# Delta rule's sample tile in column and row groups of TensorE, gated norm by quarters of the tokens: one step of a hybrid trunk

**Profiler page.** The page is one execution under the profiler, slowest core; times in us unless marked ns, Lnnn a source line. Parts: engine busy times, 40 slices in busy tenths (PEclk is TensorE's granted clock), DMA queues, the critical chain, the costliest instruction groups (busy, mean ns, idle before and its releaser), DMA issues.

```text
span 1558.6 us, 20161 instructions
## 1 busy us (share of the span) xinstructions
PE 1356.5 (87%) x8054; PEld 1071.1 (69%) x8054; DVE 642.0 (41%) x1110; ACT 352.7 (23%) x443; POOL 162.6 (10%) x271
## 2 busy tenths in 40 slices
PE   6999999999889879964999957998999729999854
PEld 3667767777789846643887846778777528878744
DVE  3667677686433042361111118979111321111106
ACT  3455453332111110040111116221000411111103
POOL 0121121200000002208300020010000020000011
PEclk9999999999899569986999987999999969999986
DMA  8555645951121201145999945469622048999724
GB/s 352 208 201 246 253 189 234 377 231 39 43 68 42 108 28 41 54 176 205 387 365 357 355 152 206 76 144 198 195 97 76 32 162 291 356 355 353 297 111 156
DMA packets 112169, 304.60 MB, mean 195 GB/s; under 512 B 39840, under 2 KB 65696, under 8 KB 88288
## 3 DMA queue, kind: packets, MB, share of 16 engines
q1 hardware_dynamic: 106416, 281.57, 50.8%
q0 software_dynamic: 5680, 22.02, 4.0%
HBM read 240.72 MB, written 62.84 MB: 195 GB/s over the span
## 4 chain that ended last, share of the span: by engine, by line
PE 50%; DMA 5%; DVE 5%; issue 2%; ACT 2%; SPq 2%; POOL 2%; POOLq 0%; DVEq 0%; ACTq 0%
PE acc L1100 16%; PE acc L807 14%; PE acc L1108 8%; PE acc L1258 2%; PE acc L1017 2%; POOL xs L2428 1%; DMA yT<-xs 1%; PE acc L817 1%; PE acc L1335 1%; PE acc L1040 1%; DVE rb L1732 1%; PE acc L826 1%; DMA big<-ys,row_of 1%; PE acc L1054 1%; DVE zT L2176 1%
## 5 line engine op out<-in xcount | busy, mean ns | idle before, releaser
L807 PE MATMUL acc<-hT,ring 128*128 128x288 f32 x1280 | 320.1, 410 | 7.7 <-DVE hT L1743 7.7
L807 PEld LDWEIGHTS acc<-hT,ring 128*128 128x128 f32 x1280 | 242.2, 191 | 91.6 <-issue 27.3
L1100 PEld LDWEIGHTS acc<-zT,ring 128*128 128x128 f32 x2176 | 254.5, 196 | 20.2 <-issue 14.3
L1100 PE MATMUL acc<-zT,ring 128*128 128x128 f32 x2176 | 255.3, 280 | 4.6 <-ACT zT L1420 2.3
L807 PE MATMUL acc<-yT,ring 128*128 128x288 f32 x640 | 160.2, 412 | 2.1 <-DVE yT L2085 2.1
L807 PEld LDWEIGHTS acc<-yT,ring 128*128 128x128 f32 x640 | 122.8, 193 | 41.9 <-issue 5.3
L1108 PE MATMUL acc<-ring,zT 128*128 128x512 f32 x272 | 124.9, 602 | 8.6 <-DVE zT L2176 2.9
L2176 DVE TENSOR_TENSOR zT<-zT,acc 128x256 f32<-128x256 f32 x32 | 13.5, 421 | 250.3 <-ACT zT L1425 250.3
L1108 PEld LDWEIGHTS acc<-ring,zT 128*128 128x128 f32 x272 | 48.9, 190 | 64.3 <-issue 62.1
L2181 DVE COPY yT<-acc 128x1024 f32<-128x1024 f32 x32 | 39.2, 1224 | 124.8 <-PE acc L1108 124.8
L1425 ACT ACTIVATE zT<-acc 128x256 f32<-128x256 f32 x32 | 12.3, 383 | 317.0 <-PE acc L1100 317.0
(11 more groups left out here) (401 smaller groups left out, 1733.3 us busy)
## 6 DMA issues: line engine op xcount, KB each, us to landing
ring<-in_w SPq DMA_DIRECT2D x102, 1024.0 KB, 8.0
ring<-in_w_mod_mix SPq DMA_DIRECT2D x24, 1024.0 KB, 9.7
ring<-in_w_mod_ffn SPq DMA_DIRECT2D x24, 1024.0 KB, 8.0
yT<-xs SPq DMA_DIRECT2D x34, 512.0 KB, 8.2
ring<-in_w_in SPq DMA_DIRECT2D x16, 1024.0 KB, 10.8
ys<-yT SPq DMA_DIRECT2D x32, 512.0 KB, 8.0
xs<-S SPq DMA_DIRECT2D x3, 4096.0 KB, 32.5
ring<-in_glu SPq DMA_DIRECT2D x8, 1024.0 KB, 9.2
```

The costliest lines, as they stand in the source:

```text
L807: mm = pe.matmul(ps[:, b, 0:HT], w[:, k, :], rhs[:, k, HT * b:HT * b + HT], start=(k == 0), stop=(k == KD - 1))
L1100: mm = pe.matmul(acc[:, H_ACC, x, P * f:P * (f + 1)], wv[:, f, k, :], xt[:, k, :], start=(k == 0), stop=(k == KD - 1), skip_group_check=True)
```

**Old kernel.**

| | us |
|---|---|
| median of 3 runs (lowest, highest) | 1564.59 (1564.23, 1565.46) |
| the profiled execution, its own time | 1560.33 |
| its span in the trace | 1558.6 |
| PE busy | 1356.5 (87%), 8054 matmul records |
| DVE, ACT, POOL busy | 642.0, 352.7, 162.6 |
| mean granted TensorE clock | 0.913 |

**Task.**

```python
sol = triangular_solve(a + eye, concat([v_beta, k_beta * exp(g)]))   # u, w
v_new = u_c - w_c @ s
o = qd_c @ s + qk_c @ v_new
s = s * gl_c + swapaxes(kd_c) @ v_new
...
o = rmsnorm(o, o_norm) * silu(z)          # per head, 128 values
out = o.reshape(B, L, GDN_V_DIM) @ w_out
```

**Change tried.** Sample tokens of four sequences are laid at 32-row steps: two halves (`i` = 0, 1) of four sequences (`g`), sequence b = 4i + g at rows 32g to 32g + 7, its eight queries at rows 32g + 8 to 32g + 15 of the key weights, zeros elsewhere. `wT4` becomes two blocks of 128 columns (`wT4_0`, `wT4_1`). In `sample_tile` u comes first (`sva0`, `svb1`: 16 matmuls of 128 columns), then for each half, head and sequence the 32 columns of `wq` are the weights, in column group g, and the state streams (128 columns): the result lies by token, with w S and q S in its rows, so it needs no turning. The result times a padded score matrix with identity rows (`qke8`) gives the outputs. `sample_states` takes for each sequence its own 32 rows, in row group g, with decayed keys padded by zero rows (`kd8`), for two heads at a time, four banks apart; POOL's mask and the extra state buffers are gone, and DVE updates the states where they lie.

The gated norm: the weight on z moves to ACT at the time z is made; DVE multiplies z by the outputs before the norm is known; `osum` sums each quarter of the tokens (144) in its own column group, so the rows are [128, 144]; root and reciprocal run on that; the roots are spread by row groups, two heads at a time; one DVE multiply per head is left, and `w0` waits for heads one by one.

```diff
@@ key_weights
+                for i in range(2):
+                    heads(f"wT4_{i}", lambda h: ur(KBGT, t, n)[:, h, :], lambda h: mt8[i][:, h, :],
+                          flatbuf(f"wT4_{i}", H, P))
@@ sample_tile
+                pe.wait_ge(dve_drained, at("read:vt4"))
+                begin("sva0")
+                begin("svb1")
+                for i in range(2):
+                    for h in range(H):
+                        pe.matmul(out[i][:, h, :], mt8[i][:, h, :], ur(VB, 4, n)[:, h, :], start=(h % 4 == 0),
+                                  stop=False, skip_group_check=True)
+                def from_state(i, h):
+                    for g in range(4):
+                        mm = pe.matmul(out[i][B * g:B * g + B, h, :], wq[i][:, h, B * g:B * g + B],
+                                       s0v[h][:, 4 * i + g, :], start=False, stop=True, skip_group_check=True)
+                pe.wait_ge(q_decayed, at("q4"))
+                pe.wait_ge(s0_in, 16 * 6)
+                for i in range(2):
+                    for h in (0, 1, 2, 4, 5, 6):
+                        from_state(i, h)
+                pe.wait_ge(s0_k3_in, 16)
...
+                pe.wait_ge(s0_q3_in, 16)
+                for i in range(2):
+                    from_state(i, 3).then_inc(acc_full, 1)
+                pe.wait_ge(qke8_in, 16 * NSEQ)
+                begin("oS")
+                for i, done, name in ((0, act_drained, "sva0"), (1, dve_drained, "svb1")):
+                    pe.wait_ge(done, at(f"read:{name}"))
+                    for h in range(H):
+                        mm = pe.matmul(out_o[:, h, B * i:B * i + B], v8[i][:, h, :], qke8[i][:, h, :],
+                                       start=(i == 0 and h == 0), stop=True, skip_group_check=True)
@@ sample_states(h0)
+                for h in (h0, h0 + 1):
                     for b in range(NSEQ):
+                        i, g = b // 4, b % 4
+                        c0, rows = P * (2 * (h - h0) + i), slice(B * g, B * g + B)
+                        mm = pe.matmul(out[:, g, c0:c0 + P], kd8[i][rows, h, :], v8[i][rows, h, :], start=True,
+                                       stop=True, skip_group_check=True)
@@ gated norm and output projection on PE
-                for b in range(2):
-                    mm = pe.matmul(ps[0:H, b, 0:HT], cst[:, MISC, 64 - h:64 - h + H], yT[:, h, HT * b:HT * b + HT],
+                for g in range(4):
+                    mm = pe.matmul(ps[B * g:B * g + B, 0, 0:HT // 2], cst[:, SEL, 64 - h:96 - h],
+                                   yT[:, h, HT // 2 * g:HT // 2 * (g + 1)], start=(h == 0), stop=(h == H - 1),
...
+                        mm = pe.matmul(out[:, g, c0:c0 + HT // 2], head_rows[rows, h, :], rb[rows, 0:HT // 2],
+                                       start=True, stop=True, skip_group_check=True)
...
-            pe.wait_ge(o_normed, at("onorm"))
+                    if m == 0:
+                        pe.wait_ge(dve_drained, at(f"onorm{k}"))
...
+                if m % 2:
+                    sample_states(m - 1)
@@ ACT
+                    act.activation(zT[:, m - QKV, :], zT[:, m - QKV, :], ACT.Copy, scale=onrm[:, 0:1]).then_inc(
...
-            act.wait_ge(at8_stored, 16)
+            drain("sva0", v8[0], flatbuf("sva0", H, P))
+            act.wait_ge(acc_full, filled("svb1"))
+            act.wait_ge(kd8_stored, 16)
             act.activation(yT[:, :, 0:SEQ], hT[:, :, 0:SEQ], ACT.Square).then_inc(
@@ DVE
+                for h in range(H):
+                    dve.tensor_copy(dst[:, h], src[:, h]).then_inc(q_decayed, up(q_decayed, "q4"))
+            tt(zT[:, :, 0:SEQ], zT[:, :, 0:SEQ], hT[:, :, 0:SEQ], ALU.mult).then_inc(o_gated, up(o_gated))
+            dve.tensor_copy(v8[1], flatbuf("svb1", H, P)).then_inc(dve_drained, up(dve_drained, "read:svb1"))
...
+                step(tt(s0v[h], s0v[h], bc(s_decay[:, h, :], 2, P), ALU.mult))
+                dve.wait_ge(acc_full, filled(f"suS{h - h % 2 + 1}"))
...
+            dve.reciprocal(rb[:, 0:HT // 2], rb[:, 0:HT // 2]).then_inc(o_root_ready, 1)
@@ POOL
+            pool.wait_ge(acc_full, filled("vt1"))
+            for v in kd8:
+                pool.memset(v, 0.0).then_inc(kd8_base, 1)
+            pool.wait_ge(acc_full, filled("vt3"))
+            for v in mt8:
+                pool.memset(v, 0.0).then_inc(mt8_base, 1)
```

More of the change, by code:

```diff
@@ L1004, in sample_tile @@
             def sample_tile():
-                t, c0, n = tiles[4]
-                pe.wait_ge(act_drained, at("read:wT4"))
+                n = tiles[4][2]
                 pe.wait_ge(dve_drained, at("read:vt4"))
-                pe.wait_ge(s0_in, 16 * H)
-                pe.wait_ge(q_decayed, at("q4"))
-                begin("vtr")
-                begin("oS")
-                out = both(buf("oS").rearrange("p b c -> p (b c)"))
-                for h in range(H):
-                    for b in range(NSEQ):
-                        pe.matmul(out[:, h, :, LS * b:LS * b + LS], s0v[h][:, b, :], wq[:, h, :, LS * b:LS * b + LS],
-                                  start=(h % 4 == 0 and b == 0), stop=False, skip_group_check=True)
@@ L1019, in sample_tile @@
-                for h in range(H):
-                    mm = pe.matmul(out[:, h, 0, :], ur(VB, t, n)[:, h, :], um(MT, t, n)[:, h, :], start=False,
-                                   stop=True, skip_group_check=True)
-                mm.then_inc(pe_half, up(pe_half, "half:oS"))
-                pe.wait_ge(act_half, at("read half:oS"))
-                vtr = flatbuf("vtr", H, P)[0:n]
-                for h in range(H):
-                    mm = pe.transpose(vtr[:, h, :], vnT[:, h, :], cst[:, IDENT, :])
@@ new lines, in sample_tile @@
+                begin("svb1")
+                out = [flatbuf(name, H, P) for name in ("sva0", "svb1")]
+                for i in range(2):
[6 more added lines that the diff above has]
+                                       s0v[h][:, 4 * i + g, :], start=False, stop=True, skip_group_check=True)
+                    return mm
@@ new lines, in _ @@
+            dve.wait_ge(o_gated, now(o_gated))
+            dve.wait_ge(dve_drained, now(dve_drained))
+            def sample_state(h):
+                step(tt(s0v[h], s0v[h], bc(s_decay[:, h, :], 2, P), ALU.mult))
+                dve.wait_ge(acc_full, filled(f"suS{h - h % 2 + 1}"))
+                state = s0v[h].rearrange("p (i g) n -> p g i n", g=4)
+                c0 = 2 * P * (h % 2)
+                su = pair(f"suS{h - h % 2}")[:, :, c0:c0 + 2 * P].rearrange("p g (i n) -> p g i n", i=2)
+                tt(state, state, su, ALU.add).then_inc(
+                    dve_drained, up(dve_drained, f"snew{h}", *[f"read:suS{h - j}" for j in range(2) if h % 2]))
@@ L2403, in _ @@
             pool.wait_ge(m32_ready, 1)
-            pool.memset(um(MT, 4, TS), 0.0).then_inc(backgrounds_ready, 1)
+            for i in range(2):
+                pool.tensor_copy(qke8[i], bc(cst[:, SEL, 0:B], 1, H)).then_inc(qke8_base, 1)
             pool.wait_ge(acc_full, filled("p29"))
```

223 lines of the change are left out of this document (123 added, 100 removed).

**Effect.** The edit saved 3.5% of the run time.

The changed kernel takes 1510.41 us (median of four executions, 1505.48 to 1513.33) against 1565.03 of the kernel before: a ratio of 0.9651, 95% interval 0.9626 to 0.9676, 54.6 us less.

What follows compares the result with a forecast made beforehand. PE, nearly alone in the chain from `o3` to `suS7`, was taken as the bound. Savings of 47.1 + 11.1 = 58.2 took the profiled 1560.33 to 1502.1; the median 4.3 higher made it 1506 us, range 1498 to 1520.

Steps and rivals of the forecast that it cites:

- tail: Behind `w0` to the end of `suS7`: seven projections of 7.96 plus state steps, 59.9 us instead of 71.0, 11.1 saved.
- Ahead of `o3`: Before the end of `o3`: larger `wT4` costs 1.7 us more; late `mt8` loads and ACT's z copies stay hidden.
- State products: Sample tile: u 3.6 us, then 64 column-group matmuls at 0.065, together 7.8; head 3's load hidden.
- Outputs: Sample tile's 16 output matmuls: 5.0 us, between 3.9 at full and 7.4 at half clock, ending at 13.9.
- Norm: Gated norm: sums 4.7 us at half clock, root and reciprocal 2.0, spread paced by DVE's 0.75 a head.
- State steps: 64 matmuls in four row groups between projections: 0.065 us each, 4.2 in all; bounds 0.24 and 0.06.
- The sum: Whole kernel: 47.1 us saved up to `w0` plus 11.1 behind it, 58.2 in all.
- Everything behind `norm_sums(1)` as long as before: Sign that the forecast is right: stages after the edited stretch keep their length.
- half clock from `o3` to `w0`: Rival: products 15.6 instead of 7.8, outputs 7.4 instead of 5.0, 10.2 us more, 1517; chance 7%.
- serial row groups: Rival: 32-row groups run one after another in state steps and spread, 11 to 20 us more, about 1522; chance 8%.
- half clock through the tail: Rival: clock 0.50 in `w0`, projections and state steps, 65.3 us more, 1572, slower; chance 2%.
- loads that are not hidden: Rival: `mt8`, head 3 or `kd8` late, some us of the 58 come back, inside the range; no own chance.

Runs made afterwards that it cites:

- run 3: Changed kernel with 48 of the 64 state-product matmuls issued one column group after another; median 1512.33 us, stretch from `o3` to `suS7` 101.2.
- Run 4: Changed kernel with the gated norm's sums, root and spread as before the change, gate product still ahead; median 1524.74 us, stretch from `o3` to `suS7` 114.4.
- run 5: Changed kernel plus three unread matmuls ahead of the wait for the squares and three behind the sums; median 1506.37 us, stretch from `o3` to `suS7` 91.7.
- run 2: Changed kernel with each head pair's 16 state-step matmuls issued one row group after another; median 1515.04 us, stretch from `o3` to `suS7` 101.2.
- run 6: Changed kernel plus unread matmuls: two in the wait for `sva0`'s drain, two behind the outputs, three behind the sums; median 1508.06 us, stretch 92.2.

**Why the prediction was right.**

Forecast 1506 (1498 to 1520), measured 1510.4. By its own steps, in us from the end of `o3`:

| step ends | forecast | measured |
|---|---|---|
| `wT4`, more than before | 1.7 | 1.8 |
| state products | 7.8 | 7.5 |
| outputs | 13.9 | 12.3 |
| squares | 15.3 | 13.7 |
| sums | 20.0 | 17.8 |
| root and reciprocal | 22.0 | 19.5 |
| spread (`w0` starts) | 27.9 | 25.5 |
| `w0` | 38.6 | 35.2 |
| tail | 59.9 | 59.4 |

- *Ahead of `o3`.* `wT4` starts without a wait, so `mt8`'s loads were hidden as costed. Of ACT's waits there the smallest was 1.3 us, not 2.6, and a copy took 0.78, not under 0.75; it still fits, and the delta rule starts at 407.9, before at 408.5. From the start of the delta rule to `wT4` the changed kernel took 3.0 us longer than the first profile of before. That is scatter: this part lies between 89.4 and 93.8 in the four profiles of before and between 89.2 and 93.7 in the ten of the changed kernel and its variants.
- *State products.* The price of column groups from the S5 layer held (0.058 against 0.065), and head 3's load was hidden. Overlap is the smaller part of the 23.8 us gained here: issued in turn at the 0.162 of run 3 the 64 would take 10.4, so it is worth 6.7. Most of the rest is the clock: eight matmuls with 128-column weights took 3.69 at half and 1.94 at full clock, so by an estimate from these the 16-column stream would have taken some 14.5 instead of 27.5 at full clock. Why the clock held for these shapes and not for that stream is open; no run separates it.
- *Outputs.* Taken at 5.0 between ends of 3.9 and 7.4; they ran at full clock in 3.7. The clock fell behind them, not in them. Here, in the sums (4.1 for 4.7) and in `w0` (9.7 for 10.7: 17.60 for the first pair less half of a later pair's 15.72) lies most of the 3.4 us by which the stretch up to `w0` did better than forecast.
- *Norm.* Half clock in the sums, 1.8 for root and reciprocal, DVE's pace in the spread (0.69 a head where 0.75 was taken): as argued. Run 4 shows what the old form costs, run 5 what the half clock costs.
- *State steps.* No row of before had four row groups of 32. The value taken, 0.065, measured 0.069; serial groups would have cost 0.17 (run 2), less than the upper bound of 0.24. By the Trainium skill's 3.07 (the page and section named under run 3) it would have been an estimated 0.079: the measurement lies nearer the row. A pair with its two changes of tiling took 1.10; its 16 matmuls alone come to 1.04 at 0.065 and to 0.93 at 0.058, so a wait of 0.08 at each change, which the prediction set beside its sum, is neither shown nor excluded.
- *The sum.* Here the size is off, though inside the range: 58.2 forecast, 62 gained in the place itself, 54.6 in the median. The term that the sum did not have is the S5 scan, 7 us longer. Its loss and the 3.7 us gained beyond the forecast have opposite signs; that the median comes within 4.4 us of the forecast is in part luck. "Everything behind `norm_sums(1)` as long as before", the prediction's test, fails in this one stage and holds in the others to some 3 us.

Of the rivals, half clock from `o3` to `w0` came true for the norm alone, which the forecast had in its price; serial row groups fell with 1.10 us a pair; half clock through the tail fell with the windows (1.00 over all 61 us); loads that are not hidden fell with the chain, in which no DMA stands.

**What to carry to other kernels.**

Look at the order of issue of small matmuls: those of this kernel, whose neighbours lie in different row or column groups, cost 2.5 to 2.8 times as much when issued group by group. A shape's price can be taken from any stage of the same trace that has it, as here from the S5 layer, together with the clock that the stretch will have. Read a gain of a few us on the stretch that was edited, and keep several profiles of both kernels: a stage far behind can take back a tenth of it, as the S5 scan did here.

**What the hardware did that was not expected.**

- A lone 32-row or 32-column matmul of 128 columns, behind another of its own group, costs 0.16 to 0.17 us at clock 1.00 (runs 2 and 3), not the whole-array 0.22 to 0.24.
- The clock stayed at 1.00 through 64 column-group matmuls and 16 outputs of 32 columns, and fell behind them, with idle gaps (unedited) or without (run 6).
- The S5 scan, the same instructions in every kernel here, took from 55.6 to 69.2 us at a mean clock from 0.87 down to 0.68, and longer in all nine profiles with the change than in all four without.
